# Hybrid attention trunk on eight cores: VectorE, ScalarE and GpSimd orders remade, transposed softmax weights split bank by bank

## The chip, the cores and the metric

One Trainium2 chip, all 8 of its cores, one launch. Each core runs the same program on its own data. The metric is the device time in microseconds (us) of the slowest core. Engines are named as in the profile: PE is TensorE, DVE is VectorE, ACT is ScalarE, POOL is GpSimd, and SP (SyncE) issues the DMAs.

## The reference, cut to what matters

One layer over 16 meta tokens and 1024 tokens of width 1024, in float32:

```python
hn = rmsnorm(h, mix_norm_g)
q, k, v, f_logit, conf_a, conf_gate, sc_b, sc_c, sc_u = split(hn @ w_in)
log_f = log_sigmoid(f_logit + b_forget); c = cumsum(log_f)
s = q k^T / 8 + c_q - c_k, causal                       # 8 heads of 64
attn = softmax(s) @ v
conf = silu(layernorm(dwconv31(conf_a * sigmoid(conf_gate)) + b)) @ w_conf_pw + b
sc   = sc_b * dwconv3(sc_c * sc_u)
h = h + concat(attn, conf, sc) @ w_out
h = h + relu(rmsnorm(h, mlp_norm_g) @ w_mlp1)**2 @ w_mlp2
out = rmsnorm(h, final_norm_g)[16:]
```

## The kernel before, in words

Each core computes 128 own query tokens and, for them, the keys and values of all tokens up to its last one, laid out as 1044 tokens (9 tiles of 116, or 3 chunks of 348; missing ones are masked). No core talks to another. Every float32 product is done as three fp32r products of parts: an operand is split into a rounded `hi` part (made by ACT as a copy with rounding) and a `lo` part (the rest, made by DVE or POOL as a subtraction), and the helper `three` issues hi·hi, hi·lo and lo·hi. So nearly everything that PE reads is first touched by ACT, then by DVE or POOL.

The order of each engine is written out by hand, one block per engine, with semaphores between them. What matters here, in the order of time:

- **Loading and values** (0 to about 52 us). x is split piece by piece; PE makes the values v of 9 token tiles (`values`) and the queries (`queries`, four ring entries). Squares of x are summed by DVE (`add_squares`, L940), turned to root mean squares by PE (`ssq`), ACT (`std`, L642) and DVE. ACT then loads another function table (L645), scales six value tiles (`value_hi`, L622), splits entry 4 and evacuates the queries (L657). DVE makes `diag` (L989), which PE needs to spread the scale over all partitions (`spread_rstd`, L1451).
- **The ring** of first weights: entries of 128x1024, loaded by SP into `raw`, split by ACT (`stream` on ACT, L594, into `w_hi`) and by DVE (`stream` on DVE, L922) or POOL (`split_ring`, L526, for the entries in `POOL_RING`) into `w_lo`. `w_hi` and `w_lo` have two places, so an entry is split only after the one two before it is used. `CONF_E`, `SC_E`, `K_E` say which entry serves which unit.
- **Units of the projections** (`FILL`): banks 6 and 7 of PSUM in turn; a unit waits until the one two before it is read. Conformer gates (`gate_sum`, `gate_rms`, `gated` on DVE, `gate_exp` on ACT), then the 31 taps of the depthwise convolution: channels 0 to 127 on DVE (`conv_taps`, L1045), channels 128 to 255 on POOL (L561, L563, after `glu_done` 2). The short convolution runs on POOL.
- **Log of the forget gate**: DVE and ACT in turn (L1077 to L1096), nine transposes by PE (L1502), a copy out of PSUM and a cumulative sum on DVE (L1125, L1135), `c_neg` with the padding (L1137), and rows of `kb` and `aug_base` in hi and lo parts (L1143 to L1149). `queries_aug` (L1154) multiplies out eight query tiles.
- **Attention**, head by head: `scores` (PE, L1547 to L1553), `row_max` (DVE, L1178), `exp` (ACT, L732), `transpose_weights` (PE, 9 transposes over 3 banks, L1560), `weights_hi` (ACT, one instruction over 3 banks, L741), `weights_lo` (DVE, one instruction, L1184), `weigh` (PE, 9 products, L1568), `out_sum` (DVE, L1195). Two heads share no banks, and the keys of the next pair (`keys`, three units each, evacuated by `key_evac` L1106, split by `key_hi` L711/L713, `key_again` L724, `key_lo` L1115/L1117) are made between them.
- **Output projection and MLP**: 36 loads of 1 MB (`in_w`), each split by ACT (`split_hi2`, L824) and by DVE (`split_lo2`, L1210) or POOL (L519, loads 0 and 11). Five raw places: a load is issued when the one that held its place is split. Load 2 follows POOL's split of load 0; loads 4 and 5 follow unit sc12; the load of h follows the last transposed weights.

Of the kernel before, what the change touches and what calls it, by code (L numbers as in the profile page):

```python
# [68 lines left out]
ROW_HI, ROW_LO = 64, 96  # L69
# [7 lines left out]
PW_E = 14  # L77
N_E = 19
# [9 lines left out]
POOL_RING = (6, 9, 14, 16, 17, 18)  # L88
# [30 lines left out]
FILL = ["ssq", "q", "bc2", "qt", "conf00", "conf01", "bc0", "sc00", "conf10", "bc1", "conf11", "sc01", "k0c0", "k0c1", "k0c2", "sc02",  # L119
# [5 lines left out]
def build(nc, xt, x_own, par, consts, pad, w_v, w_1, w_2, g_fin, out):  # L125
    with ExitStack() as ctx:
# [15 lines left out]
        def sem(name):  # L142
# [87 lines left out]
        row_kind = sb("row_kind", [2 * HEADS, 3], F32)  # L230
# [68 lines left out]
        lf_act, lf_dve, lft_done, lft_evac, aug_step, aug_set, aug_sel, aug_ready = (sem(n) for n in (  # L299
            "lf_act", "lf_dve", "lft_done", "lft_evac", "aug_step", "aug_set", "select_set", "aug_ready"))  # L300
# [133 lines left out]
        def _(sp):  # L434
# [32 lines left out]
            for i in range(2):  # L467
                sp.dma_start(pad_row[HEADS * i:HEADS * (i + 1), :], pad).then_inc(s_pad, 16)
# [18 lines left out]
            sp.wait_ge(t_done, HEADS)  # L487
# [11 lines left out]
        def _(pool):  # L499
# [79 lines left out]
            split_ring(SC_E[1, 2])  # L579
# [7 lines left out]
        def _(act):  # L587
# [48 lines left out]
            for e in range(1, 4):  # L636
                stream(e)
# [62 lines left out]
            stream(11)  # L700

# [13 lines left out]
            def key_again(hd):  # L715
# [94 lines left out]
            def split_hi2(m, parts=slice(None)):  # L810
# [8 lines left out]
                elif m == 3:  # L819
                    act.wait_ge(t_done, HEADS)  # L820
# [97 lines left out]
        def _(dve):  # L918
# [54 lines left out]

            add_squares(5, 1)
# [827 lines left out]
```

## Time and profile before

| | us |
|---|---|
| time, median of 2 runs | 304.84 (304.47 to 305.22) |
| the profiled execution's own time | 304.2 |
| its span, slowest core (core 3) | 302.4 |
| spans of all cores | 300.0 to 302.4 |
| mean granted TensorE clock, cores | 0.977 to 0.988 of full speed |
| busy share PE, DVE, ACT, POOL | 92%, 77%, 62%, 25% |

The span runs from the first to the last instruction of a core; the time of the execution is 1.8 us longer. A matmul that follows another closely overlaps it, so PE's idle time, not its busy share, tells where PE stood. All rows are of core 3 unless a row's view names another.

### The profile page before, as it was taken

The page shows a single profiled execution, that of the slowest core. Times are in us where ns is not written, and L with a number is a line of the kernel's source. Part 1 is how long each engine was busy: PE and PEld are TensorE (multiplying, and loading weights), DVE is VectorE, ACT ScalarE, POOL GpSimd, SP SyncE. Part 2 cuts the span into 40 slices and gives each one's busy share as a digit, 9 for nine tenths or more (in the row PEclk, how much of TensorE's full clock was granted, in tenths as well). Part 3 has the DMA queues.
Part 4 walks back from the last instruction along what each step waited for, and adds up shares of the span by engine and source line. Part 5 has one row for each costly group of instructions (what it writes and reads, how often), then busy time and mean ns, then how long its engine had stood idle before and what let it go on. Part 6 is the DMA issues. An engine that isn't in the chain of part 4 may idle for free.

```text
span 302.4 us, 4379 instructions; the slowest of 8 cores (300.0 to 302.4 us)
## 1 busy us (share of the span) xinstructions
PE 278.0 (92%) x1673; PEld 247.1 (82%) x1673; DVE 232.4 (77%) x300; ACT 188.3 (62%) x252; POOL 75.8 (25%) x101
## 2 busy tenths in 40 slices
PE   6999989899999788898899789889999999999992
PEld 6999978799999787897899678767788887787771
DVE  2899961949689999768866567899587878877764
ACT  2689824842331634715846968689776877785833
POOL 0000001020305988888203776000420000000000
PEclk9999999799999999799999999999999999999998
DMA  6999063034046112002262069999999999999901
GB/s 170 294 309 313 13 177 102 9 129 141 0 104 180 37 39 72 2 0 69 67 202 81 2 208 292 319 335 283 320 338 343 342 347 341 349 334 343 333 38 69
DMA packets 11861, 56.33 MB, mean 186 GB/s; under 512 B 1456, under 2 KB 2608, under 8 KB 7232
## 3 DMA queue, kind: packets, MB, share of 16 engines
q1 hardware_dynamic: 11840, 56.05, 57.8%
q8 instruction: 13, 0.21, 0.3%
q14 instruction: 8, 0.07, 0.1%
HBM read 55.52 MB, written 0.52 MB: 185 GB/s over the span
## 4 chain that ended last, share of the span: by engine, by line
DVE 30%; PE 28%; DMA 22%; ACT 8%; issue 7%; POOL 3%; SPq 1%; DVEq 0%; ACTq 0%; POOLq 0%
DMA raw_r<-in_w 11%; DVE slot L1210 6%; PE ps L1361 6%; DMA raw_x<-in_w 6%; PE ps L1362 6%; PE ps L1363 6%; DMA x_raw<-in_xt 5%; ACT slot L824 3%; DVE x_raw L940 3%; DVE w_lo L922 3%; PE ps L1458 2%; PE ps L1560 2%; POOL w_lo L526 2%; PE ps L1568 2%; DVE dw L1045 2%
## 5 line engine op out<-in xcount | busy, mean ns | idle before, releaser
L1210 DVE TENSOR_TENSOR slot<-raw_r,slot 128x2048 fp32r<-128x2048 f32 (+1 forms) x23 | 48.1, 2103 | 7.2 <-ACT slot L824 7.2
L824 ACT ACTIVATE slot<-raw_r 128x2048 fp32r<-128x2048 f32 (+1 forms) x23 | 40.3, 1767 | 9.9 <-DMA raw_r<-in_w 9.5
L1361 PE MATMUL ps<-wv_hi,x 128*116 128x256 f32 (+1 forms) x144 | 43.0, 298 | 1.6 <-DVE x L954 1.6
L1363 PE MATMUL ps<-wv_hi,x 128*116 128x256 f32 (+1 forms) x144 | 41.9, 291 | 0.0
L1362 PE MATMUL ps<-wv_lo,x 128*116 128x256 f32 (+1 forms) x144 | 41.9, 291 | 0.0
L1210 DVE TENSOR_TENSOR slot<-raw_x,slot 128x2048 fp32r<-128x2048 f32 x13 | 30.7, 2360 | 7.1 <-ACT slot L824 7.1
L824 ACT ACTIVATE slot<-raw_x 128x2048 fp32r<-128x2048 f32 x15 | 28.7, 1915 | 9.6 <-DMA raw_x<-in_w 9.6
L1361 PE MATMUL ps<-x,w_hi 128*128 128x348 f32 x96 | 31.7, 331 | 1.9 <-DVE w_lo L922 1.1
L594 ACT ACTIVATE w_hi<-raw 128x1024 fp32r<-128x1024 f32 x19 | 20.0, 1056 | 18.1 <-PE ps L1363 11.8
L1362 PE MATMUL ps<-x,w_hi 128*128 128x348 f32 x96 | 30.9, 321 | 0.0
L1363 PE MATMUL ps<-x,w_lo 128*128 128x348 f32 x96 | 30.7, 320 | 0.0
L1361 PEld LDWEIGHTS ps<-wv_hi,x 128*116 128x116 f32 x144 | 26.9, 187 | 2.3 <-issue 1.9
L1362 PEld LDWEIGHTS ps<-wv_lo,x 128*116 128x116 f32 x144 | 27.0, 187 | 0.4
L526 POOL TENSOR_TENSOR w_lo<-raw,w_hi 128x1024 fp32r<-128x1024 f32 x6 | 15.3, 2549 | 47.1 <-ACT w_hi L594 47.0
L1363 PEld LDWEIGHTS ps<-wv_hi,x 128*116 128x116 f32 x144 | 26.9, 187 | 0.0
L1361 PE MATMUL ps<-slot,hn_hi 128*128 128x512 f32 x64 | 25.9, 404 | 1.0 <-DVE slot L1210 0.6
L1361 PE MATMUL ps<-slot,at_hi 128*128 128x512 f32 x64 | 26.1, 408 | 0.4 <-DVE at_lo L1317 0.3
L1363 PE MATMUL ps<-slot,at_lo 128*128 128x512 f32 x64 | 25.3, 396 | 0.0
L1362 PE MATMUL ps<-slot,hn_hi 128*128 128x512 f32 x64 | 25.3, 395 | 0.0
L1363 PE MATMUL ps<-slot,hn_lo 128*128 128x512 f32 x64 | 25.3, 395 | 0.0
L1362 PE MATMUL ps<-slot,at_hi 128*128 128x512 f32 x64 | 25.3, 395 | 0.0
L561 POOL TENSOR_TENSOR conf<-glu,prm 128x128 f32<-128x128 f32 x31 | 17.1, 553 | 13.2 <-DVE glu L1026 10.8
(210 smaller groups left out, 661.1 us busy)
## 6 DMA issues: line engine op xcount, KB each, us to landing
raw_r<-in_w SPq DMA_DIRECT2D x21, 1024.0 KB, 10.9
raw_x<-in_w SPq DMA_DIRECT2D x15, 1024.0 KB, 10.2
raw<-in_w SPq DMA_DIRECT2D x19, 512.0 KB, 4.2
x_raw<-in_xt SPq DMA_DIRECT2D x8, 290.0 KB, 11.1
x_raw<-in_xt SPq DMA_DIRECT2D x8, 232.0 KB, 7.8
raw<-in_w_v SPq DMA_DIRECT2D x3, 520.0 KB, 8.1
raw<-in_w_v SPq DMA_DIRECT2D x2, 260.0 KB, 4.2
h<-in_x_own SPq DMA_DIRECT2D x1, 512.0 KB, 10.4
```

The source lines that it names most:

```text
L526: nc.gpsimd.tensor_tensor(w_lo[:, e % 2, :], raw[:, raw_slot(WV + e), 0:D], w_hi[:, e % 2, :].bitcast(F32), ALU.subtract).then_inc(ring_lo ...
L561: nc.gpsimd.tensor_tensor(tap[:, k % 2, :], glu[1][:, k:k + P], w, ALU.mult).then_inc(tap_done, 1)
L594: nc.scalar.activation(w_hi[:, e % 2, :], raw[:, raw_slot(n), 0:D], ACT.Copy).then_inc(ring_hi, 1)
L824: nc.scalar.activation(slot2[m % SLOT2][:, 0, c], raw2[raw2_slot(m)][:, c], ACT.Copy).then_inc(hi2_done, 1)
L922: nc.vector.tensor_tensor(w_lo[:, e % 2, :], raw[:, raw_slot(WV + e), 0:D], w_hi[:, e % 2, :].bitcast(F32), ALU.subtract).then_inc(ring_lo, 1)
L940: nc.vector.tensor_tensor(acc[:, c], acc[:, c], x_raw[:, k, c], ALU.add).then_inc(acc_done, 1)
L1045: nc.vector.scalar_tensor_tensor(dst, glu[0][:, k:k + P], w, dst, ALU.mult, ALU.add).then_inc(conv_step[0], 1)
L1210: nc.vector.tensor_tensor(t[:, 1, c], raw2[raw2_slot(m)][:, c], t[:, 0, c].bitcast(F32), ALU.subtract).then_inc(lo2_done, 1)
L1361: nc.tensor.matmul(dst, stat[0], mov[0], start=first, stop=False)
L1362: nc.tensor.matmul(dst, stat[0], mov[1], start=False, stop=False)
L1363: return nc.tensor.matmul(dst, stat[1], mov[0], start=False, stop=last)
L1458: nc.tensor.matmul(dst[:, 0:2 * n], w[0][:, c], tokens[:, :, k, :], start=k == 0, stop=False)
```

## The change

1. **Query and gate stage.** ACT and DVE split ring entry 1 right after entry 0, ahead of `value_raw(3)`, `squares_of` and `add_squares(6, 1)`. DVE makes `diag` ahead of `value_lo(0)`.
2. **Conformer first.** Entries 6 and 7 are now the second conformer half (both on POOL), 8 and 9 the short convolution's (both on DVE), entry 18 moves from POOL to DVE. PE's units change order with them. `gated(1)` and so POOL's 31 taps come before the log of the forget gate; DVE's own taps are spread 8, 4, 4, 3, 4, 8 instead of 10, 10, 5, 6.
3. **Padding and forget rows.** `c_neg` (L1137) is gone: signs are put into `row_kind`, the padding is written by ACT as rows of `kb` of its own (a third padding DMA of 33 KB), `aug_base` gets ones there by POOL, `select` adds a third block. The PSUM copy `lf_t` and the eight `aug_q` products go from DVE to ACT (`query_rows`).
4. **Weights bank by bank.** `transpose_weights`, `weights_hi`, `weights_lo` and `weigh` go bank by bank in the order 2, 0, 1, with a semaphore step for each: three instructions of 116x384 instead of one of 116x1152 on ACT and on DVE.
5. **Orders around them.** The norm's logarithm goes behind `exp(3)` on ACT, its statistics on DVE are parted from its last step; `mixed_hi(0)` and `mixed_lo(0)` go ahead of `stream(15)`; `weights_hi(5)` goes ahead of `stream(17)` and `split_hi2(0)`; on DVE `key_lo(3, (2,))` goes ahead of `mixed_lo(1)`, and `short_lo(0)` and `stream(18)` follow `short_evac(1, 0)`.

```diff
-CONF_E = {(0, 0): 4, (0, 1): 5, (1, 0): 7, (1, 1): 8}
-SC_E = {(0, 0): 6, (0, 1): 9, (0, 2): 11, (1, 0): 16, (1, 1): 17, (1, 2): 18}
+CONF_E = {(0, 0): 4, (0, 1): 5, (1, 0): 6, (1, 1): 7}
+SC_E = {(0, 0): 8, (0, 1): 9, (0, 2): 11, (1, 0): 16, (1, 1): 17, (1, 2): 18}
+PT_BANKS = (2, 0, 1)
-POOL_RING = (6, 9, 14, 16, 17, 18)
+POOL_RING = (6, 7, 14, 16, 17)
...
 # ACT
             stream(0)
+            stream(1)
+            value_raw(3)
             for n in (2, 1):
                 squares_of(len(PIECES) - n)
-            value_raw(3)
...
             stream(11)
+            act.wait_ge(s_pad, 48)
+            act.wait_ge(aug_set, 1)
+            nc.scalar.activation(kb[ROW_HI:ROW_PAD + HEADS, :], pad_row[:, :], ACT.Copy).then_inc(pad_set, 1)
+            act.wait_ge(lft_done, 1)
+            nc.scalar.activation(three_chunks(lf_t[:, :]), ps[0:2 * HEADS, 0:NC3, 0:CH], ACT.Copy).then_inc(lft_evac, 1)
...
             def weights_hi(hd):
-                act.wait_ge(t_done, hd + 1)
-                if hd:
-                    act.wait_ge(pv_done, hd)
-                nc.scalar.activation(pt[0:TW, 0, :].rearrange("p (b c) -> p b c", b=NC3), ps[0:TW, 3 * s:3 * s + 3, 0:3 * P],
-                                     ACT.Copy).then_inc(pthi_done, 1)
+                for n, b in enumerate(PT_BANKS):
+                    act.wait_ge(t_done, NC3 * hd + n + 1)
+                    if hd and n == 0:
+                        act.wait_ge(pv_done, hd)
+                    nc.scalar.activation(pt[0:TW, 0, 3 * P * b:3 * P * (b + 1)], ps[0:TW, 3 * (hd % 2) + b, 0:3 * P], ACT.Copy).then_inc(pthi_done, 1)
...
-            stream(17)
-            split_hi2(0)
             weights_hi(5)
+            stream(17)
             key_hi(3, (2,))
             mixed_hi(1)
+            split_hi2(0)
+            key_again(7)
             stream(18)
-            key_again(7)
...
 # DVE
-            stream(7)
-            conv_taps(range(CONF_K // 3))
-            value_lo(7)
-            short_evac(0, 0)
+            conv_taps(range(8))
             gate_sum(1, 0)
             stream(8)
-            conv_taps(range(CONF_K // 3, 2 * CONF_K // 3))
+            value_lo(7)
             gate_sum(1, 1)
             gate_rms(1)
+            gated(1)
+            conv_taps(range(8, 12))
+            stream(9)
+            short_evac(0, 0)
+            conv_taps(range(12, 16))
             stream(10)
             value_lo(8)
...
-            mixed_lo(1)
             key_lo(3, (2,))
+            mixed_lo(1)
+            out_sum(5)
             short_evac(1, 0)
-            out_sum(5)
+            short_lo(0)
+            stream(18)
             row_max(7)
...
 # PE
             spread_rstd(0)
-            values(7)
-            short_conv(0, 0)
+            values(7, range(KT // 2))
             conformer(1, 0)
+            values(7, range(KT // 2, KT))
+            conformer(1, 1)
             spread_rstd(1)
             values(8, range(KT // 2))
-            conformer(1, 1)
+            short_conv(0, 0)
             values(8, range(KT // 2, KT))
...
             def weigh(hd):
-                pe.wait_ge(ptlo_done, hd + 1)
-                for t in range(NT):
+                for n, b in enumerate(PT_BANKS):
+                    pe.wait_ge(ptlo_done, NC3 * hd + n + 1)
+                    for t in range(3 * b, 3 * b + 3):
```

## Rows read from the trace of the kernel before

**Rows 1.** The page: busy us, share of the span and instructions of each engine

```profile
PE 278.0 (92%) x1673; PEld 247.1 (82%) x1673; DVE 232.4 (77%) x300; ACT 188.3 (62%) x252; POOL 75.8 (25%) x101
```

**Rows 2.** Timeline of PE, instructions that followed a wait: start, duration, [idle, releaser]

```profile
40.25 0.50 PE L1361 MATMUL ps<-w_hi,x 128*128 128x512 f32 x1 [0.82 <-DVE w_lo L922]
...
54.27 0.82 PE L1451 MATMUL ps<-diag,ones 116*128 116x348 f32 x2 [1.79 <-DVE diag L989]
...
103.86 0.40 PE L1361 MATMUL ps<-x,w_hi 128*128 128x348 f32 x1 [1.05 <-DVE w_lo L922]
...
108.85 0.43 PE L1547 MATMUL ps<-k_ev,q_h 128*128 128x348 f32 x1 [0.93 <-DVE k_ev L1115]
...
122.16 1.09 PE L1568 MATMUL ps<-pt,v_sp 116*128 116x256 f32 x7 [2.31 <-DVE pt L1184]
...
143.83 0.39 PE L1568 MATMUL ps<-pt,v_sp 116*128 116x256 f32 x1 [1.05 <-DVE pt L1184]
...
148.36 0.43 PE L1361 MATMUL ps<-x,w_hi 128*128 128x348 f32 x1 [0.83 <-DVE mix_lo L1200]
...
172.13 1.09 PE L1568 MATMUL ps<-pt,v_sp 116*128 116x256 f32 x7 [2.15 <-DVE pt L1184]
```

**Rows 3.** Windows: length, busy us (instructions) PE PEld DVE ACT POOL, PEclk, DMA share, GB/s

```profile
123.30:126.70 3.40, 3.40 (x17) 3.40 (x15) 2.49 (x5) 3.21 (x4) 3.01 (x6) 0.50 0.02 5
...
123.30:148.30 25.00, 23.07 (x149) 21.88 (x147) 19.69 (x30) 14.14 (x21) 19.40 (x34) 0.93 0.07 22
```

**Rows 4.** Timeline of ACT: table load, queries, softmax weights, rows of kb

```profile
50.16 1.28 ACT L645 ACT_TABLE_LOAD   x1
...
56.13 0.69 ACT L657 ACTIVATE q_tok<-ps,rstd_q 128x512 f32<-128x512 f32 x1
...
117.43 1.11 ACT L741 ACTIVATE pt<-ps 116x1152 fp32r<-116x1152 f32 x1
...
124.25 1.08 ACT L724 ACTIVATE kb<-k_ev 64x1044 fp32r<-64x1044 f32 x1
```

**Rows 5.** Timeline of DVE and of POOL around 80 us, and of DVE at 114

```profile
80.42 2.48 DVE L1045 SCALAR_TENSOR_TENSOR dw<-glu,prm,dw 128x128 f32<-128x128 f32 x1
82.83 0.34 DVE L1045 SCALAR_TENSOR_TENSOR sc<-glu,prm,sc 128x128 f32<-128x128 f32 x1
...
114.12 0.56 DVE L1045 SCALAR_TENSOR_TENSOR sc<-glu,prm,sc 128x128 f32<-128x128 f32 x1
...
80.34 2.42 POOL L526 TENSOR_TENSOR w_lo<-raw,w_hi 128x1024 fp32r<-128x1024 f32 x1 [11.78 <-ACT w_hi L594]
```

**Rows 6.** Timeline of DVE: forget chain (first, last of ten), scan, later steps

```profile
87.90 0.23 DVE L1077 TENSOR_TENSOR lf<-f_raw,rstd 116x72 f32<-116x72 f32 x1
...
91.07 0.31 DVE L1096 TENSOR_TENSOR lf_out<-lf,prm 116x144 f32<-116x144 f32 x1
...
96.23 2.32 DVE L1135 TENSOR_TENSOR_SCAN c_t<-lf_t 16x1044 f32<-16x1044 f32 x1
...
98.59 1.26 DVE L1137 SCALAR_TENSOR_TENSOR c_neg<-c_t,pad_row 16x1044 f32<-16x1044 f32 x1
...
102.51 1.20 DVE L922 TENSOR_TENSOR w_lo<-raw,w_hi 128x1024 fp32r<-128x1024 f32 x1
...
116.14 0.51 DVE L1106 TENSOR_TENSOR k<-ps,rstd_bc 128x348 f32<-128x348 f32 x1
116.68 1.86 DVE L1154 TENSOR_SCALAR aug_q<-aug_base,select 64x128 fp32r<-64x128 f32 x6
...
120.75 1.36 DVE L1184 TENSOR_TENSOR pt<-ps,pt 116x1152 fp32r<-116x1152 f32 x1
```

**Rows 7.** Timeline of POOL and of DVE in stage G

```profile
170.47 4.57 POOL L519 TENSOR_TENSOR slot<-raw_x,slot 128x2048 fp32r<-128x2048 f32 x1
...
173.46 2.69 DVE L1117 TENSOR_TENSOR k_od<-k,k_od 64x1044 fp32r<-64x1044 f32 x1
```

**Rows 8.** Timeline of ACT, the last split of an MLP weight

```profile
289.51 2.01 ACT L824 ACTIVATE slot<-raw_r 128x1024 fp32r<-128x1024 f32 x2 [1.37 <-DMA raw_r<-in_w]
```

More of the change, by code:

```diff
@@ L466, in _ @@
             sp.wait_ge(v_done, NT)
-            for i in range(2):
+            for i in range(3):
                 sp.dma_start(pad_row[HEADS * i:HEADS * (i + 1), :], pad).then_inc(s_pad, 16)
@@ L632, in _ @@
             stream(0)
+            stream(1)
+            value_raw(3)
             for n in (2, 1):
                 squares_of(len(PIECES) - n)
-            value_raw(3)
-            for e in range(1, 4):
-                stream(e)
+            stream(2)
+            stream(3)
             act.wait_ge(ready, 1)
@@ L684, in _ @@
             gate_exp(0)
+            stream(8)
             value_hi(7)
+            gate_exp(1)
             rms_columns(1)
-            stream(8)
             stream(9)
             stream(10)
-            gate_exp(1)
             value_hi(8)
@@ L700, in _, with query_rows @@
             stream(11)
+            act.wait_ge(s_pad, 48)
[3 more added lines that the diff above has]
+            nc.scalar.activation(three_chunks(lf_t[:, :]), ps[0:2 * HEADS, 0:NC3, 0:CH], ACT.Copy).then_inc(lft_evac, 1)
+            def query_rows(heads):
+                act.wait_ge(aug_step, 7)
+                act.wait_ge(select_set, 1)
+                for hd in heads:
+                    nc.scalar.activation(aug_q[HD:P, hd, :], aug_base[HD:P, :], ACT.Copy, scale=select[HD:P, hd:hd + 1]).then_inc(aug_ready, 1)
             def key_hi(p, parts):
@@ L780, in _ @@
             exp(2)
+            query_rows((4, 5))
+            key_hi(2, (0,))
+            weights_hi(2)
+            exp(3)
             act.wait_ge(ln_step, 3)
@@ L972, in value_lo @@
                                                ALU.mult, ALU.subtract).then_inc(v_evac, 1)
+            stream(0)
             add_squares(5, 1)
-            stream(0)
+            stream(1)
             add_squares(6, 1)
             add_squares(7, 1)
-            for e in range(1, 4):
-                stream(e)
+            stream(2)
+            stream(3)
             dve.wait_ge(std_done, 2)
@@ L1144, in _ @@
-            nc.vector.tensor_tensor(own_lo[:, :], c_neg[:, OWN0:TOK], own_hi[:, :].bitcast(F32), ALU.subtract).then_inc(aug_step, 1)
+            nc.vector.tensor_tensor_scan(c_t[:, :], lf_t[:, :], lf_t[:, :], 0.0, ALU.add, ALU.bypass).then_inc(aug_step, 1)
+            minus_key, is_query, is_key, minus_query = (row_kind[:, i:i + 1] for i in range(4))
+            hi_rows, lo_rows = (slice(r, r + 2 * HEADS) for r in (ROW_HI, ROW_LO))
+            dve.wait_ge(aug_step, 1)
+            dve.wait_ge(aug_set, AUG_SET)
@@ L1145, in _ @@
+            nc.vector.tensor_scalar(aug_base[hi_rows, :], own_hi[:, :].bitcast(F32), is_query, is_key, ALU.mult, ALU.add).then_inc(aug_step, 1)
+            dve.wait_ge(aug_step, 6)
+            nc.vector.tensor_scalar(aug_base[lo_rows, :], own_lo[:, :], minus_query, is_key, ALU.mult, ALU.add).then_inc(aug_step, 1)
             key_evac(0, 2)
+            key_lo(0, (0,))
             stream(12)
-            link(nc.vector.scalar_tensor_tensor(kb[lo_rows, :], c_neg[:, :], is_key, kb[hi_rows, :].bitcast(F32), ALU.mult, ALU.subtract), 2)
@@ L1157, in _, with norm_statistics @@
             short_evac(0, 2)
-            dve.wait_ge(aug_sel, 1)
-            queries_aug(range(1))
-            key_lo(0, (0, 1, 2))
-            def layer_norm():
+            key_lo(0, (2,))
+            def norm_statistics():
                 b = bank("lnt")
@@ L1240, in _ @@
             out_sum(2)
+            mixed_lo(0)
             stream(15)
-            mixed_lo(0)
             key_lo(2, (2,))
@@ L1267, in _ @@
             out_sum(4)
-            short_lo(0)
             weights_lo(5)
             row_max(6)
+            key_lo(3, (2,))
             mixed_lo(1)
-            key_lo(3, (2,))
+            out_sum(5)
             short_evac(1, 0)
-            out_sum(5)
+            short_lo(0)
+            stream(18)
             row_max(7)
```

119 lines of the change are left out of this document (53 added, 66 removed).

## The prediction

> **What bounds the kernel now.** I read the page first: PE is busy 92% of the span, DVE 77%, ACT 62% [rows 1]. The change takes no matmul away, so it can only give back PE's idle time and the time in which PE ran at a low clock. The second view is therefore PE's timeline, for the instructions that followed a wait [rows 2]. By stage, on core 3: A (to 50 us) 0.82 at 40.25; B (50 to 64) 1.79 at 54.27; C (64 to 91.5) nothing; D (to 110) 1.05 and 0.93; E (to 127) 2.31 at 122.16; F (to 148.4) 1.05 and 0.83; G (to 180) 2.15 at 172.13. These eight are 10.9 us, and DVE's result ends every one of them. The third view is the windows: from 123.3 to 126.7 the granted clock was 0.50, that is 1.2 GHz instead of 2.4, right after the wait of 2.31 [rows 2, 3]. PE worked through those 3.4 us at half speed, so the stretch cost 1.7 us. Behind 201 us the MLP waits for loads: ACT's last split began 1.37 us after ACT was free, when its DMA landed [rows 8].
>
> **The change part by part**, against the profiled execution's own 304.2 us (span 302.4 and 1.8 around it), 0.6 below the median of the runs.
>
> *A.* Entry 1 was split behind two sums of squares. With it ahead of them, DVE has it some 1.5 us sooner, more than the wait of 0.82 [rows 2]. What moves behind it (value_raw(3), the squares) is needed only by the queries and by ssq later. **-0.8**; between 0 and -1.0, for core 3's wait is not the longest of the cores.
>
> *B.* `diag` no longer waits for ACT's table load (50.16 to 51.44, [rows 4]) and value_hi(0). The 1.79 at 54.27 goes. PE is then free from 54.27 - 1.79 = 52.5; it spreads one chunk and makes 18 matmuls of tile 6, some 2.4 us at full clock, so to 54.9, and then transposes the queries, which ACT evacuates at 56.13 to 56.82, behind the table load, six value tiles and stream(4), none of which moves [rows 4]. PE waits there 2.0 us instead. Before, it reached the same place later because it had waited and run slowly. **0**; between -1.8, if the clock stays up, and +0.3.
>
> *C.* The order of units changes, not their sum. POOL gets entries 6 and 7, one after the other at 2.42 each [rows 5]; I find both done 1.5 us or more before PE. POOL's 62 tap instructions wait for `glu` 1, which DVE made after the forget chain, so behind 91.4 [rows 6]; now it is made right after the gates of the second half, which I place near 80.3. The taps were beside the scan; now they are beside DVE's own taps and the forget chain.
>
> *What POOL does to DVE.* A DVE tap issued at 80.42 took 2.48 us while POOL's split ran from 80.34 to 82.76; the next took 0.34 [rows 5]. With POOL's small taps beside it a DVE tap took 0.56 [rows 5]. In G, k_od took 2.69, ending only after POOL's 4.57 us instruction had ended at 175.04 [rows 7]. So a DVE instruction with two SBUF inputs stands until POOL's running one is over, and I price it so: +0.22 for a small one, the rest of POOL's instruction for one behind a split. The Trainium skill's "SBUF — State Buffer", section "Who interferes with whom", says the same as a rule: the shared port pair is an exclusive lock, and issue order decides who blocks. It speaks against this change, which puts POOL's taps beside DVE's longest serial chain. By that rule, the trace agrees; without it, the sum would be that of rival 1.
>
> *D.* The forget chain is ten DVE instructions from 87.90 to 91.38, seven with two SBUF inputs, and PE took its result with no wait [rows 6]. POOL's taps are now beside it: 7 x 0.22 = 1.5 us, and PE waits that long at 91.5 (bounds 0 and 3.5, if each instruction meets a whole POOL tap). ACT meanwhile writes the padding and then copies `lf_t`, two passes of 1044 columns at 1.08 each [rows 4], behind stream(11), so the scan starts near 95.7 instead of 96.23. `c_neg`, 1.26, is gone [rows 6]. But w_lo(12), which ended the wait of 1.05, now stands behind the low rows of kb (one pass like `c_neg`, 1.26), two short ones (0.4 each, below the one-bank 0.51) and the first part of key_lo (696 columns, 0.8 by the 1.20 of 1024) [rows 6]: 103.7 - 0.5 - 1.26 + 2.9 = 104.9. PE starts keys(1, 0) there, 1.0 us later than before, and then finds its scores operands ready, so that the 0.93 is saved. **0**; between -2.0, if POOL and DVE don't meet, and +2.0.
>
> *E.* Weights_lo(0) ended at 122.1. DVE loses six query products (1.86) and two taps (2 x 0.56) ahead of it, and gains the price of three pieces. A piece of one bank lies between a third of 1.36 and the 0.51 of a one-bank read [rows 6]; I take 0.5, so +0.2 a head on DVE. On ACT it is likewise between 0.37 and 0.51 against 1.11 [rows 4], +0.3 a head. Result 122.1 - 1.9 - 1.1 + 0.2 = 119.3; PE is there at 119.85. The 2.31 goes. Late next are the rows of kb: PE ends k1c2 at 119.85, and then follow 0.5 on DVE and on ACT half a pass and two whole ones of 1.08 [rows 4], that is to 123.0; PE, with weigh(0), nine transposes and three products between (1.1 to 1.2, 1.1 and 0.4), wants them at 122.4. **-1.7**; between -2.3 and -1.0.
>
> *F.* The norm moves behind exp(3), so weigh(2) no longer waits; mixed_lo(0) is ready before PE, but then w_lo(15) is last, and PE waits 0.7 for it. 1.05 + 0.83 - 0.7: **-1.2**; between -1.9 and 0.
>
> *G.* The wait of 2.15 was ACT's: split_hi2(0) stood ahead of weights_hi(5). It is turned round and weigh(5) starts at once. Then short_conv(1, 1) waits for mixed_lo(1), which is now behind key_lo(3, (2,)); that stands behind POOL's split of entry 17 (about 169.4 to 171.8) and ends near 172.9, so PE starts at 173.3, where it started before. Next, POOL splits load 0 for 4.57 us, from 172.5 to 177.1; short_lo(0) and w_lo(18) on DVE have two SBUF inputs and stand until then, and PE waits for w_lo(18) to 178.5, as before [rows 7]. **0**; between -2.2 and +1.
>
> *Clock.* Core 3 had two slow stretches, after 1.79 and after 2.31. B keeps one. E loses its cause, but D and G now hold waits of 1.5 to 2.2. I let one take the other's place: **0**, between -1.7 and +3.4.
>
> *Queues.* The third padding DMA is one issue on SP ahead of entries 11 to 13. Load 2 follows POOL's split of load 0, whose end moves from 175.04 to 177.1 on the scale of PE's work, so the loads start 2.1 us less early than PE gains; loads 4 and 5 and h follow PE. I take it that the gaps of the DMA between 175 and 200 hide it.
>
> Sum: -0.8 - 1.7 - 1.2 = -3.7, and 304.2 - 3.7 = **300.5 us**.
>
> **The rivals.**
>
> 1. *G pays.* If short_lo(0) and stream(18) get in before POOL's split, or short_conv(1, 1) is ready when PE is, the 2.15 of G is saved, and without that wait no slow stretch replaces E's: 300.5 - 2.15 - 1.7 = 296.7. For it: one exchange of ACT's order removes the wait's cause. Against it: the 2.69 and the 4.57 of [rows 7].
> 2. *POOL's taps in C and D cost more than they free: slower.* Between 80.3 and 93 DVE has 8 taps, 2 splits and the 7 of the chain beside POOL. If each loses a whole POOL instruction, about 0.5 instead of 0.22, that is 17 x 0.28 = 4.8 us more, first on w_lo(10), which has 0.1 us to spare, then on the forget gate, and nothing behind takes it up. 300.5 + 4.8 = 305.3. It decides from a wait of about 5 us at 91.5. Against it: the tap of DVE at 114.12 took 0.56 beside POOL's, not 0.8 [rows 5].
> 3. *The loads pace.* If the DMAs had no room, the end would come only 3.7 - 2.1 = 1.6 us sooner: 302.6. For it: ACT waits for loads to the last one [rows 8]. Against it: loads 4, 5 and all that follow are issued by work that PE leads.
> 4. *The split by banks does nothing.* It starts weigh at most 1.11 - 0.37 = 0.7 us sooner a head, and only where ACT's copy is what ends last; E and G are won by order. Then the sum is the forecast's, for I gave it no gain of its own.
>
> **How the numbers follow.** Forecast (with 4) 0.53, rival 1 0.22, rival 2 0.10, rival 3 0.15. The range runs from 297.2 (part of rival 1) to 304.0 (short of rival 2). Two per cent of 304.84 is 6.1 us, about what a measurement of this kernel can tell from no change: faster than 298.7 holds most of rival 1 and a little of the forecast, 0.25; slower than 310.9 would need rival 2 and three slow stretches, 0.03; the rest, 0.72, lies within.
>
> **What would show it.** Right: no wait at 40, none at L1451, a wait of about 2 us at the query transposes (L1483); one of 1 to 2 us ahead of the nine transposes of the forget gate; DVE's chain L1077 to L1096 about 5 us long; no wait ahead of weigh(0), weigh(2) and weigh(5); about 2 us ahead of both short_conv(1, 1) and short_conv(1, 2), with POOL's 4.57 us instruction over DVE's w_lo(18). Wrong: w_lo(18) done before POOL's split ends (rival 1); keys(0, 0) waiting for w_lo(10) (rival 2); more waits of ACT for loads, with PE idle in the MLP by over 2 us (rival 3); an end before 297 or behind 304.

## The result and the profile after

The changed kernel took **301.24 us** (median, 300.0 at the lowest) where the kernel before took 305.53 in the same call: ratio 0.985, 95% interval 0.982 to 0.988. The forecast was 300.5, from 297.2 to 304.0. The profiled execution took 300.0 us. Some executions of these kernels had cores at a lower clock and took 310 to 327 us: the medians count them, the ratios do not, and in one experiment below, e8_mixed_first, all six were such, so its time is not compared.

The page's first line, to be read against [rows 1], and the spans of three cores with their mean granted clock:

```profile
PE 276.4 (93%) x1673; PEld 247.8 (83%) x1673; DVE 233.7 (78%) x307; ACT 194.6 (65%) x278; POOL 72.6 (24%) x104
```

```profile
core 0: 293.7 us, clock 0.992
...
core 3: 298.2 us, clock 0.971
...
core 7: 298.2 us, clock 0.977
```

PE's work is the same 1673 matmuls. ACT and DVE have more instructions, the pieces of one bank among them, and ACT has 6.3 us more work. The slowest core went from 302.4 to 298.2, and core 0 from 301.9 to 293.7: the time is that of the slowest, so it shows the smaller of these gains.

PE's timeline on core 3, instructions that followed a wait (start, duration, [idle, releaser]), the answer to [rows 2]:

```profile
8.17 0.53 PE L1368 MATMUL ps<-wv_hi,x 128*116 128x256 f32 x1 [2.76 <-DVE x L970]
...
56.39 0.30 PE L1490 MATMUL ps<-const_sb,q_tok 128*128 128x128 f32 x1 [1.74 <-ACT q_tok L659]
...
90.57 0.36 PE L1510 MATMUL ps<-const_sb,lf_out 116*16 116x116 f32 x2 [1.51 <-DVE lf_out L1114]
...
103.11 0.40 PE L1368 MATMUL ps<-x,w_hi 128*128 128x348 f32 x1 [2.01 <-DVE w_lo L938]
...
122.88 0.43 PE L1559 MATMUL ps<-kb,aug_q 128*128 128x348 f32 x1 [0.71 <-ACT kb L736]
...
143.82 0.40 PE L1368 MATMUL ps<-x,w_hi 128*128 128x348 f32 x1 [1.26 <-DVE w_lo L938]
...
168.43 0.59 PE L1465 MATMUL ps<-x_sc,w_hi 128*128 128x260 f32 x1 [1.92 <-DVE mix_lo L1206]
```

Six of the eight waits of [rows 2] are gone: nothing at 40, at `diag`, ahead of the first scores, or ahead of weigh(0), weigh(2) and weigh(5). Two places still wait. keys(1, 0) waits for w_lo(12), by 2.01 where it was 1.05, and keys(3, 0) by 1.26 for w_lo(15), where it was 0.83 for mixed_lo(0). With the four new ones these are 9.2 us between the first x and 180 us. Over the eight cores, PE's waits between 5 us and the start of the MLP's first product went from a mean of 15.8 to 12.7 us, and that product starts at 193.5 instead of 198.9.

The windows on core 3 (length, busy us of PE, PEld, DVE, ACT, POOL, granted clock, DMA share, GB/s), beside [rows 3]:

```profile
7.90:11.30 3.40, 3.13 (x14) 3.17 (x15) 2.99 (x8) 2.22 (x5) 0.00 (x0) 0.50 0.98 293
52.00:58.00 6.00, 4.26 (x34) 3.90 (x33) 5.94 (x11) 6.00 (x12) 0.00 (x0) 1.00 0.00 0
102.90:106.30 3.40, 3.19 (x12) 3.22 (x13) 2.56 (x4) 2.07 (x4) 3.09 (x5) 0.58 0.51 153
167.50:175.00 7.50, 6.57 (x28) 6.32 (x29) 7.08 (x8) 5.30 (x6) 4.57 (x1) 0.55 0.05 9
```

The stretch at 1.2 GHz behind 55 us, which six of the eight cores had before, is on none. Half speed now comes at 8 us (four cores), 103 (three of these) and 166 to 175 (all eight). Its sum ahead of the MLP is nearly the old one, 7.7 us a core against 7.2.

POOL's taps lie over the forget chain. DVE's timeline, three of its instructions, and POOL's below it; [rows 6] had the first at 0.23 and the last at 0.31:

```profile
84.99 0.30 DVE L1095 TENSOR_TENSOR lf<-f_raw,rstd 116x72 f32<-116x72 f32 x1
...
88.91 0.44 DVE L1109 TENSOR_TENSOR lf<-lf,lf 116x72 f32<-116x72 f32 x1
...
89.91 0.51 DVE L1114 TENSOR_TENSOR lf_out<-lf,prm 116x144 f32<-116x144 f32 x1
```

```profile
88.86 0.40 POOL L563 TENSOR_TENSOR conf<-glu,prm 128x128 f32<-128x128 f32 x1
89.34 0.45 POOL L565 TENSOR_TENSOR dw<-dw,conf 128x128 f32<-128x128 f32 x1
...
167.90 4.57 POOL L521 TENSOR_TENSOR slot<-raw_x,slot 128x2048 fp32r<-128x2048 f32 x1 [0.95 <-ACT slot L840]
```

The chain is 5.4 us long, from 3.5. In stage G, DVE's short_lo(0) (`mix_lo<-sc,mix_hi`) stood until POOL's 4.57 us were over (167.90 + 4.57 = 172.47):

```profile
169.02 3.60 DVE L1210 TENSOR_TENSOR mix_lo<-sc,mix_hi 128x128 fp32r<-128x128 f32 x1
172.55 1.21 DVE L938 TENSOR_TENSOR w_lo<-raw,w_hi 128x1024 fp32r<-128x1024 f32 x1
```

The wait for w_lo(18) behind it was 0.74 to 0.77 on five cores and none on the other three. On core 0:

```profile
171.09 0.36 PE L1465 MATMUL ps<-x_sc,w_hi 128*128 128x260 f32 x1 [0.76 <-DVE w_lo L938]
```

### The profile page after: what moved, and what is told of

It reads as the page before. It is cut to its first block, busy times and chain, and to the rows that moved or that the text cites. A ratio compares the mean times of both kernels' runs of the same rounds, so it can differ in the third digit from the quotient of the medians.

```text
span 298.2 us, 4419 instructions; the slowest of 8 cores (293.7 to 298.2 us)
## 1 busy us (share of the span) xinstructions
PE 275.4 (92%) x1673; PEld 246.6 (83%) x1673; DVE 233.3 (78%) x307; ACT 194.4 (65%) x278; POOL 72.8 (24%) x104
## 4 chain that ended last, share of the span: by engine, by line
PE 37%; DMA 23%; DVE 21%; ACT 10%; issue 7%; SPq 0%; ACTq 0%; DVEq 0%
DMA raw_r<-in_w 11%; PE ps L1368 10%; PE ps L1369 10%; PE ps L1370 10%; DMA raw_x<-in_w 6%; DVE slot L1216 6%; DMA h<-in_x_own 4%; ACT slot L840 3%; DVE w_lo L938 2%; PE ps L1569 2%; DMA x_raw<-in_xt 2%; PE ps L1465 1%; DVE mix_lo L1210 1%; ACT w_hi L595 1%; ACT v_sp L623 1%
## 5 line engine op out<-in xcount | busy, mean ns | idle before, releaser
L1368 PE MATMUL ps<-wv_hi,x 128*116 128x256 f32 (+1 forms) x144 | 42.4, 294 | 2.5 <-DVE x L970 2.5
L1370 PE MATMUL ps<-wv_hi,x 128*116 128x256 f32 (+1 forms) x144 | 41.3, 287 | 0.0
L1369 PE MATMUL ps<-wv_lo,x 128*116 128x256 f32 (+1 forms) x144 | 41.3, 287 | 0.0
L1368 PE MATMUL ps<-x,w_hi 128*128 128x348 f32 x96 | 32.3, 337 | 3.0 <-DVE w_lo L938 3.0
L1369 PE MATMUL ps<-x,w_hi 128*128 128x348 f32 x96 | 31.5, 328 | 0.0
L1370 PE MATMUL ps<-x,w_lo 128*128 128x348 f32 x96 | 31.4, 327 | 0.0
L595 ACT ACTIVATE w_hi<-raw 128x1024 fp32r<-128x1024 f32 x19 | 20.0, 1061 | 13.7 <-PE ps L1466 7.2
L1368 PEld LDWEIGHTS ps<-wv_hi,x 128*116 128x116 f32 x144 | 26.4, 183 | 3.0 <-issue 2.6
L1369 PEld LDWEIGHTS ps<-wv_lo,x 128*116 128x116 f32 x144 | 26.3, 183 | 0.4
L1370 PEld LDWEIGHTS ps<-wv_hi,x 128*116 128x116 f32 x144 | 26.3, 183 | 0.0
L528 POOL TENSOR_TENSOR w_lo<-raw,w_hi 128x1024 fp32r<-128x1024 f32 x5 | 12.0, 2407 | 40.9 <-ACT w_hi L595 40.9
L1368 PEld LDWEIGHTS ps<-x,w_hi 128*128 128x128 f32 x96 | 18.6, 194 | 3.3 <-issue 3.3
```

Of the source, the lines that this page charges most:

```text
L528: nc.gpsimd.tensor_tensor(w_lo[:, e % 2, :], raw[:, raw_slot(WV + e), 0:D], w_hi[:, e % 2, :].bitcast(F32), ALU.subtract).then_inc(ring_lo ...
L595: nc.scalar.activation(w_hi[:, e % 2, :], raw[:, raw_slot(n), 0:D], ACT.Copy).then_inc(ring_hi, 1)
L1368: nc.tensor.matmul(dst, stat[0], mov[0], start=first, stop=False)
L1369: nc.tensor.matmul(dst, stat[0], mov[1], start=False, stop=False)
L1370: return nc.tensor.matmul(dst, stat[1], mov[0], start=False, stop=last)
```

## The experiments

Ratios are to the kernel before, which ran beside each on the same chip; its median was 307.12 us with the first four kernels, 304.46 with e5, e7, e8 and e9, and 305.67 with the last four. So times of different calls are compared by ratio, and the changed kernel's own 0.985 [0.982, 0.988] was measured in yet another call.

### What the split by banks is worth

**e1_one_piece**: the changed kernel, weights copied and subtracted in one piece.

```
-                for n, b in enumerate(PT_BANKS):
-                    act.wait_ge(t_done, NC3 * hd + n + 1)
...
+                nc.scalar.activation(pt[0:TW, 0, :]..., ps[0:TW, 3 * s:3 * s + 3, 0:3 * P], ACT.Copy).then_inc(pthi_done, 1)
```

> The changed kernel, but weights_hi and weights_lo are again one instruction each over three banks (the order of the transposes by banks stays). Theory (the order of the engines brought the gain, the split by banks nothing of its own): within 0.5 us of the changed kernel, near 301; no wait ahead of weigh(0), as DVE's one piece ends 0.4 us before PE is there. Rival (the split by banks is what lets weigh start in time): weigh(0), weigh(2) and others wait 0.5 to 1.0 us each, the time is 1.5 to 3 us longer, near 303 to 304.

Measured: 302.19 us, ratio 0.986 [0.980, 0.991]. No wait came back ahead of weigh(0), weigh(2) or weigh(5); the wait ahead of short_conv(1, 1) was 2.12 instead of 1.92.

**e2_banks_alone**: the kernel before with the split and the bank order, and no other order changed.

```
+PT_BANKS = (2, 0, 1)
...
-                pe.wait_ge(ptlo_done, hd + 1)
-                for t in range(NT):
+                for n, b in enumerate(PT_BANKS):
+                    pe.wait_ge(ptlo_done, NC3 * hd + n + 1)
+                    for t in range(3 * b, 3 * b + 3):
```

> The kernel before with the split by banks alone (order 2, 0, 1), nothing else changed. Theory of the prediction (at most 0.7 us a head and only where ACT's copy ends last): the three waits of PE for pt (2.31, 1.05, 2.15) shrink by less than 0.9 each, together by 1 to 2.5 us; the time is 0 to 1.5 us shorter, 304 to 305.5. Rival (the split alone does what the change brought): 4 us shorter, near 301.5.

Measured: 308.37 us, ratio 1.004 [1.001, 1.007]. PE's timeline on core 3:

```profile
121.99 1.55 PE L1570 MATMUL ps<-pt,v_sp 116*128 116x256 f32 x9 [1.47 <-DVE pt L1184]
126.13 0.74 PE L1551 MATMUL ps<-kb,aug_q 128*128 128x348 f32 x3 [0.58 <-ACT kb L725]
142.55 1.55 PE L1570 MATMUL ps<-pt,v_sp 116*128 116x256 f32 x9 [0.42 <-DVE pt L1184]
148.01 0.43 PE L1361 MATMUL ps<-x,w_hi 128*128 128x348 f32 x1 [1.06 <-DVE mix_lo L1200]
```

The waits for pt did shrink, 2.31 to 1.47, 1.05 to 0.42 and 2.15 to 0.70, which is 2.9 us, more than the 1 to 2.5 expected. But PE now waits longer for what stands behind the pieces: on core 3 0.58 for kb (none before), 1.06 and another 0.73 for mix_lo (0.83 in one), 1.17 for k_od (0.63). The MLP's first product started at 199.2, no sooner than 198.9, and the time, expected 0 to 1.5 us shorter, was 0.4% longer. With e1, whose interval holds the changed kernel's ratio: the gain is that of the other points of the change, and what the split adds to them is too small to see here.

### The two moves whose worth was put at nothing

**e3_taps_late**: POOL's first tap also waits for the end of the forget chain.

```
             pool.wait_ge(glu_done, 2)
+            pool.wait_ge(lf_dve, 10)
```

> The changed kernel, but POOL's first tap also waits for the last step of the forget chain (lf_dve 10), as in effect before. Theory (two SBUF inputs on DVE stand while POOL's instruction runs): the ten steps of the chain take 3.5 us again instead of 5.4, PE's wait of 1.5 ahead of the forget transposes is gone, and the taps of POOL end some 9 us later and then lengthen DVE's last taps, so that the whole is between 1 us shorter and 1 us longer than the changed kernel. Rival (the chain is long for another reason): it stays at 5.4 us and the wait at 1.5.

Measured: 303.85 us, ratio 0.990 [0.985, 0.995]. The chain was 3.5 us long again, its instructions back at their old sizes, and PE took its result with no wait (DVE's timeline, core 3):

```profile
84.94 0.22 DVE L1096 TENSOR_TENSOR lf<-f_raw,rstd 116x72 f32<-116x72 f32 x1
...
87.57 0.23 DVE L1110 TENSOR_TENSOR lf<-lf,lf 116x72 f32<-116x72 f32 x1
...
88.11 0.31 DVE L1115 TENSOR_TENSOR lf_out<-lf,prm 116x144 f32<-116x144 f32 x1
```

Nothing was won by it. The taps now fell beside DVE's scan and splits, w_lo(12) came later, and the wait for it was 2.1 to 3.8 us instead of 1.7 to 2.0. So the 1.5 us at the forget gate are real and are POOL's, but the place behind it was late by DVE's queue, and took back what was given.

**e4_diag_late**: value_lo(0) ahead of `diag` on DVE, as before the change.

```
+            value_lo(0)
             dve.wait_ge(s_const, 16)
...
-            value_lo(0)
```

> The changed kernel, but DVE makes value_lo(0) ahead of diag again. Theory of the prediction (stage B costs the same either way): PE waits 1.8 ahead of spread_rstd and 0.3 or less ahead of the query transposes, with conformer(0, 0) starting within 0.3 us of the changed kernel's place where the clock stays up; the slow stretch at 55 us comes back on most cores, as before, and costs 1.7 us on those. So the time is 0 to 2 us longer, 301 to 303. Rival (the place of the wait does not matter for the clock): no slow stretch near 55 on any core, time as the changed kernel's.

Measured: 302.55 us, ratio 0.987 [0.980, 0.993]. PE's timeline on core 3 has the wait of before, in place of the one at L1490:

```profile
55.01 0.82 PE L1458 MATMUL ps<-diag,ones 116*128 116x348 f32 x2 [1.79 <-DVE diag L1005]
```

The stretch at half speed near 55 us came back on two cores of eight, not on six. So the wait's place explains it at most in part, and what set it off in the kernel before stays open. What it costs can be read: from PE's product for the sums of squares (`ssq`) to conformer(0, 0) were 13.66 us on the six cores without it and 15.17 on the two with it, where the changed kernel took 13.55 on all eight. The order alone is worth 0.1 us, the stretch 1.5.

### Which wait is made by which queue

**e5_queries_early**: ACT evacuates the queries ahead of two value tiles and entry 4.

```
             value_hi(3)
-            value_hi(4)
-            value_hi(5)
-            stream(4)
...
             nc.scalar.activation(q_tok[:, :], ps[:, bank("q"), :], ACT.Copy, scale=rstd_q[:, :]).then_inc(q_evac, 1)
+            value_hi(4)
+            value_hi(5)
+            stream(4)
```

> ACT evacuates the queries ahead of value_hi(4), value_hi(5) and stream(4). My theory (the queue of ACT makes the wait): the wait of 1.74 at L1490 goes, and since PE's next work (tile 6 with entry 4) then comes as much earlier, up to 0.5 of it may come back as a wait for w_lo or x parts. Stage B ends 1.2 to 1.7 us sooner, the entry to the MLP 1.2 to 1.7 sooner, the end 0.5 to 1.7 sooner: 299.7 to 300.7 beside 301.2 for the changed kernel. Rival (values are late next): L1368 or L1374 waits for x_lo of tiles 4 or 5 by 1.5 or more, and the time stays at 301.2.

Measured: 299.61 us, ratio 0.983 [0.979, 0.987]. The 1.74 is gone; 0.62 for `aug_q` stands on some cores at 61 us. The MLP's first product started at 193.5 as a mean, no sooner than in the changed kernel, but these cores had 9.8 us at half speed ahead of it against 7.7. From `ssq` to conformer(0, 0) the four cores with no half-speed stretch at 49 us took 11.62 us, for 13.55 in the changed kernel, and the four with one 13.2: the move is worth 1.9 us there, and the clock took most of it back on half of the cores. The ratio's interval overlaps the changed kernel's, so a gain in the time is not shown.

**e6_w12_first**: the split of entry 12 ahead of key_lo(0, (0,)) on DVE.

```
-            key_lo(0, (0,))
             stream(12)
+            key_lo(0, (0,))
             key_lo(0, (1,))
```

> stream(12) stands ahead of key_lo(0, (0,)) on DVE, the changed kernel else. Theory (the wait of 1.7 to 2.0 ahead of keys(1, 0) is DVE's order, key_lo in front): it falls by the length of that instruction, 0.9 to 1.0, to 0.75 to 1.1, and nothing waits for key_lo(0) in its place; the slow stretch at 103 us on four of the cores is seen on fewer. End 0.7 to 1.1 sooner, 300.1 to 300.5, or up to 1.7 more on cores that lose the slow stretch. Rival (the split is late by its landing or by ACT): the wait stays at 1.7 to 2.0 and the end at 301.2.

Measured: 298.94 us, ratio **0.978** [0.973, 0.982]. The wait fell to 0.75 (1.0 on cores 5 and 6), shorter by about 1.0, close to the 1.08 us of the instruction that had stood in front; nothing waited for key_lo(0, (0,)) in its place, and no core had the half-speed stretch at 103 us. The MLP began 1.1 us sooner, at 192.4.

**e7_split0_dve**: DVE, not POOL, splits load 0, behind stream(18).

```
-POOL_LO = (0, 11)
+POOL_LO = (11,)
...
             stream(18)
+            split_lo2(0)
             row_max(7)
```

> The split of load 0 (POOL, 4.57 us) is made by DVE, behind stream(18). Theory of the lock (a DVE instruction with two SBUF inputs stands until POOL's running one is over): short_lo(0), 3.60 us in the changed kernel's profile, takes 0.25 to 0.35, w_lo(18) is ready 3.3 us sooner, and the wait ahead of short_conv(1, 2), 0.8 to 2.3 us, is gone on every core; the split takes DVE 2.2 to 2.7 us ahead of row_max(7), and up to 1 us comes back as a wait for the softmax. End 0 to 1.5 us sooner, 299.7 to 301.2. Rival (short_lo(0) is slow by itself, by its shape or by PSUM): it stays at 3 us or more, the wait stays, and with 2.4 us more on DVE the end is 1 to 2.4 us later, 302.2 to 303.6.

Measured: 301.04 us, ratio 0.987 [0.982, 0.992]. DVE's timeline on core 3:

```profile
166.68 0.28 DVE L1209 TENSOR_TENSOR mix_lo<-sc,mix_hi 128x128 fp32r<-128x128 f32 x1
167.63 1.22 DVE L937 TENSOR_TENSOR w_lo<-raw,w_hi 128x1024 fp32r<-128x1024 f32 x1 [0.67 <-ACT w_hi L594]
168.77 2.28 DVE L1215 TENSOR_TENSOR slot<-raw_x,slot 128x2048 fp32r<-128x2048 f32 x1
```

The same instruction on the same operands: 0.28 us where it had been 3.60, with POOL's out of the way, and no wait ahead of short_conv(1, 2) on any core. The lock is shown, and so is its price. The time did not move. DVE took on 2.28 us, and ahead of the MLP PE now waited for other results: 0.9 for `sc_s` on four cores, 0.8 to 1.3 for `o_tok` on three, 0.7 to 1.3 for `h` on four. The MLP's first product came at 192.4, 1.1 us sooner, but the stretch behind it rose from a mean of 102.9 to 103.8.

**e8_mixed_first**, and once more as **e8b_mixed_again**: mixed_lo(1) ahead of key_lo(3, (2,)) on DVE.

```
+            mixed_lo(1)
             key_lo(3, (2,))
-            mixed_lo(1)
             out_sum(5)
```

> mixed_lo(1) stands ahead of key_lo(3, (2,)) on DVE. My theory: the wait of 1.92 ahead of short_conv(1, 1) was made by DVE's order alone: it falls to 0 to 0.3. POOL's 4.57 us split stays, so the wait ahead of short_conv(1, 2), 0.8 to 2.3 on core 3 and 0, grows by 1.2 to 1.9 to 2.0 to 4.2, and the sum of the two is the same within 0.7: the end stays within 0.7 of 301.2. Rival (the two waits are separate costs): the second stays as it was and the end is 1.5 to 1.9 us sooner, 299.3 to 299.7.

> The kernel of e8_mixed_first once more. There four cores of a run ran with a granted clock of 0.81 from 183 us on and ended at 308.8 to 310.1, the others at 294.7 to 299.7. If the order brings the low clock about (a wait of 3.7 us ahead of short_conv(1, 2), the longest of any kernel here), it comes back in all runs. If it was the chip's state at the time, there are runs in which all cores end at 295 to 300, as theory and rival of the order have it.

Measured: 311.79 us the first time, which is not compared; 301.26 us the second time (two executions, on another chip), ratio 0.986 [0.979, 0.992], with no core at 0.81. In the first, four or six cores of every execution had a mean clock of 0.885 to 0.917, and in the trace cores 0, 1, 6 and 7 were at 0.81 from 183 us to the end. So the order does not bring the low clock about by itself; why all six executions had it the first time stays open. PE and DVE on core 3, second time:

```profile
171.27 0.56 PE L1465 MATMUL ps<-x_sc,w_hi 128*128 128x260 f32 x1 [3.67 <-DVE w_lo L938]
```

```profile
166.19 3.81 DVE L1210 TENSOR_TENSOR mix_lo<-sc,mix_hi 128x128 fp32r<-128x128 f32 x1
```

The wait of 1.92 fell to 0.59 (now for POOL's w_lo), and the next grew to 3.67; together 4.3, as 1.92 + 2.33 = 4.25 on core 5 of e6, which reached the place at full clock:

```profile
171.39 0.36 PE L1465 MATMUL ps<-x_sc,w_hi 128*128 128x260 f32 x1 [2.33 <-DVE w_lo L938]
```

Two waits of one stage, and one cause: POOL's instruction of 4.57 us ends when it ends. The rival of separate costs fell by the waits; the time alone, with an interval of 0.7% to either side, could not tell.

### All four moves, and what the MLP gives back

**e9_all_orders** is e5, e6, e7 and e8 in one.

> Four moves together: the queries early on ACT, stream(12) ahead of key_lo(0, (0,)), mixed_lo(1) ahead of key_lo(3, (2,)), and load 0 split by DVE. If PE's waits set the end: 1.74 at the queries, 0.7 to 1.1 at w_lo(12), 1.92 and 0.8 to 2.3 in the last stage go, 5.2 to 7 us of waits, of which 1 to 2 come back elsewhere: the entry to the MLP is 3.5 to 5.5 us sooner and so is the end, 295.7 to 297.7. Rival (the loads of the MLP pace the rest once the entry comes sooner): the entry is 3.5 to 5.5 us sooner but the MLP takes 2 to 4 us longer, with waits of ACT or DVE for DMA and of PE for slot, and the end is 299 to 300.5.

Measured: 298.56 us, ratio **0.981** [0.977, 0.984]. The MLP's first product starts at 190.3 as a mean, 3.2 us sooner than in the changed kernel and less than the 3.5 expected at the least: 1.1 us of the wait for w_lo(18) was left, and waits of 0.9 for `sc_s`, up to 1.5 for `o_tok` and up to 1.4 for `h` had come, as in e7. Behind it the mean goes from 102.9 to 104.1 us, so that the cores end 1.9 us sooner as a mean and the slowest 1.4 (296.8 against 298.2).

**e10_fewer_bytes** is e9 with half the columns of nine loads of MLP weights left out, **e11_before_fewer** the kernel before with the same.

```
-                sp.dma_start(raw2[raw2_slot(m)], w_2[m]).then_inc(s_raw2[raw2_slot(m)], 16)
+                c = slice(0, D) if m >= 10 and m % 3 == 1 else slice(0, 2 * D)
+                sp.dma_start(raw2[raw2_slot(m)][:, c], w_2[m][:, c]).then_inc(s_raw2[raw2_slot(m)], 16)
```

> The four moves together (as e9), and of nine of the 32 loads of MLP weights behind the tenth (entries 10, 13 to 34) only half the columns are fetched, 4.5 MB less of some 38; the other half of the buffer keeps what an earlier load left, and all the arithmetic stays. At the 343 GB/s of the stream that is 13 us of DMA time. Theory (the loads pace the MLP): in e9 the stretch from the entry to the end is 104.1 us as a mean of the cores, with 2.2 of PE's waits; with room on the DMAs the waits of ACT and DVE for raw_r and raw_x go, PE's waits fall under 0.8, the stretch falls to 101.5 to 102.7, and the end comes 1.4 to 2.6 sooner than e9: 296.0 to 297.2. Rival (PE paces and the DMAs only look full): stretch and end as in e9, 298.2 to 299.0.

> The kernel before with the same nine loads halved (half the columns not fetched, all arithmetic kept). There the stretch behind the entry is 102.4 us with 1.0 of PE's waits, so if the loads pace it too it falls by 0.4 to 1.0: end 0.4 to 1.0 sooner, ratio to before 0.9967 to 0.9987. If PE alone paces: ratio 1.000 within 0.0015. If the loads were the whole bound (last landing plus 12.7 us on every core), the end would come 5 us or more sooner, ratio under 0.984.

Measured: e10 295.51 us, ratio 0.967 [0.963, 0.972]; e11 303.07, ratio 0.991 [0.988, 0.995]. ACT's waits behind 190 us on core 3 (total, times, longest), first e9, then e10:

```profile
ACT slot L839 <- DMA raw_x<-in_w: 10.9, 9, 1.8
ACT slot L839 <- DMA raw_r<-in_w: 8.3, 9, 1.6
```

```profile
ACT slot L840 <- DMA raw_r<-in_w: 4.7, 4, 1.5
ACT slot L840 <- DMA raw_x<-in_w: 2.2, 5, 0.8
```

And the window from 196 to 280 us on core 3, e9 and e10 (columns as above):

```profile
196.00:280.00 84.00, 82.15 (x365) 64.95 (x364) 66.08 (x35) 65.12 (x51) 4.61 (x1) 1.00 1.00 342
```

```profile
196.00:280.00 84.00, 83.90 (x378) 67.66 (x377) 68.83 (x37) 65.19 (x53) 4.88 (x1) 1.00 0.86 279
```

With 4.5 MB less to fetch, PE makes 378 matmuls in that window where it made 365, at the same clock (this core had begun the MLP at 190.8 in e9 and at 188.8 in e10). The stretch behind the MLP's first product is 101.0 us instead of 104.1 in e10, and 100.53 instead of 102.35 in e11, where it is 100.4 to 100.8 on every core: close to PE's own length, with 0.4 us of waits left. So the loads cost 1.8 us in the kernel before and 3.1 in e9. For the changed kernel, of which no such version was run, 102.9 less 100.5 gives an estimate of 2.3. The loads pace part of the MLP. They are not the whole bound: e11 gained 2.6 us by its ratio (0.0086 of 305.67), more than the 0.4 to 1.0 expected, and under the 5 of a whole bound. e10, 3.1 us sooner than e9 by the medians of two calls, also gained more than the 1.4 to 2.6 expected.

That an MLP which begins sooner loses more is not shown. e5, e7 and e9 were measured in one call. e5 began at 193.5, 5.4 us ahead of the kernel before, and took 102.2 us, no longer than that kernel; e7 began at 192.4 and took 103.8, e9 at 190.3 and took 104.1. What goes with the length is how much was still to be fetched when the MLP began: 30.5 MB in e5 and 31.2 in e7 and e9 (transfers that start behind its first product, means of the cores). At the 342 GB/s of e9's window the 0.7 MB between them are about 2 us, an estimate, for 1.6 and 1.9 measured. In the changed kernel the four cores that began last (194.4 to 195.0) had 31.0 to 31.2 MB left and took 102.7 to 103.8 us, the others 30.3 to 30.7 MB and 102.0 to 102.8. No run moved the loads alone, so this stays argued; and e1 to e4, in another call, took 103.4 to 104.3 us with 30.1 to 30.8 MB, so lengths are best compared within a call.

## Why the prediction was right, and where it was not

It gave -3.7 us. The profiled executions differ by 4.2 (304.2 and 300.0), the medians of one call by 4.3, and 305.53 x 0.985 leaves 4.6. The time, the range and most of the waits were right. The sum was close partly by luck, as its steps show. The table has how many us sooner than in the kernel before PE started the same work, beside the forecast's own running sum.

| PE's first product of | forecast | core 3 | mean of eight cores |
|---|---|---|---|
| conformer(0, 0), behind A and B | 0.8 | 2.2 | 2.4 |
| scores(0), behind C and D | 0.8 | 0.3 | 1.6 |
| weigh(0), behind E | 2.5 | 2.8 | 4.2 |
| weigh(3), behind F | 3.7 | 4.6 | 5.3 |
| the output projection, behind G | 3.7 | 4.1 | 5.4 |
| the MLP | 3.7 | 4.3 | 5.5 |
| the end | 3.7 | 4.2 | 5.0 |

On core 3, B gave 1.4 us more than forecast, C and D took 1.9 that were put at nothing (a part of it by the half-speed stretch at 103 us), E and F gave 1.4 more, and G took 0.5. Most of this cancels.

- *The eight waits.* They leave out 2.7 us of core 3's: 0.50 at 100.7, then 0.63, 0.28 and 0.50 between 176 and 179, and 0.82 at 191.6. In the changed kernel only 0.44, ahead of 187, is left of these places.
- *A, -0.8.* On core 3 the wait at 40 is gone, as stated; four other cores still have 0.3 to 1.1 near 38.
- *B, 0.* The wait moved to the queries and was 1.74 for the 2.0 given. The order alone was worth nothing, as stated: `ssq` to conformer(0, 0) is 13.55 us now and was 13.65 on three cores of the kernel before. But on its other five cores it was 15.2, with the half-speed stretch behind 54 us, and in the changed kernel that stretch was gone on all eight. **This term was mis-sized**: I let the moved wait keep the slow stretch, and it did not. e4 shows that the order alone doesn't decide it.
- *POOL and DVE.* 1.5 us at the forget gate, 1.51 measured, and here two errors met. The chain grew by 1.95 us: 1.57 on the seven instructions priced, and 0.39 on two TENSOR_SCALARs that were priced at nothing. But DVE began the chain 2.9 us sooner and PE came to it 2.5 us sooner, and that hid the other 0.4. e3 and e7 show the cause by taking it away: 5.4 to 3.5 us for the chain, 3.60 to 0.28 for short_lo(0). The Trainium skill's "SBUF — State Buffer", section "Who interferes with whom", has the port pair that DVE and GpSimd share as an exclusive lock, held for the whole instruction; here the trace agrees, with 3.60 against 0.28.
- *D, 0.* Between the forget gate and keys(1, 0) PE took 12.5 us on core 3 (90.57 to 103.11), by my sum 11.9 (104.9 less 93.0). The scan took 2.50 for 2.32, the rows of kb 1.47 for 1.26, key_lo 1.08 for 0.8, w_lo(12) 1.31 for 1.20: each a little longer than I took, 0.8 together. Two of these prices came from other instructions although the kernel before had the same ones: the low rows of kb were 1.33 there, and k_ev 64x696 was 1.16. e6 shows that the order of two DVE instructions there is worth a wait of 1.0.
- *E, -1.7.* The 2.31 went; kb came late next, with 0.71 for the 0.6 given. The three pieces of a head took 1.49 together on DVE, as taken, and 1.25 on ACT, where 1.4 was taken.
- *F, -1.2.* Of the waits only 0.6 went: w_lo(15) was waited for by 1.26, not 0.7.
- *G, 0.* The first wait was 1.92 ahead of short_conv(1, 1), as forecast, with POOL's 4.57 over short_lo(0). The second, given as about 2 us, was 0.74 to 0.77 on five cores and none on three, since all eight ran at half speed there and reached the place later. Cores that came at full clock, in e3 to e6, waited 2.33. So the mechanism held and its size was masked by the clock.
- *Clock, 0.* As a mean of the cores the sum held, 7.2 and 7.7 us at half speed. Core 3, for which the term was written, had two stretches before (6.8 us) and four now (13.7 us). That this cost so little was not foreseen: behind 166 us half speed uses up time in which PE would have waited for DVE (second wait 2.33 at full clock, 0 to 0.8 here).
- *Queues.* "The gaps of the DMA hide it" was too kind. On core 3 POOL's split of load 0 ended at 172.5, 2.6 us sooner than before, where the MLP began 4.3 sooner. The stretch behind the MLP's first product grew by 0.5 us as a mean, with the DMAs 99 to 100% busy until the last load.

Of the rivals, *G pays* fell: both waits of G came, and where e7 took the second away, others took its place. *POOL's taps cost more* fell: 0.2 an instruction, not 0.5, and w_lo(10) was ready. *The loads pace* is true in part: it had 2.1 us of the gain lost behind the start of the MLP, and 0.5 were. *The split by banks does nothing* is what e1 found, within its interval of 0.6% to either side, and e2 adds that alone it costs 0.4%.

Best of the versions tried are e6 and e9, at 0.978 and 0.981; their intervals overlap, and neither was run beside the changed kernel itself.

## What to carry to other kernels

Price a moved instruction by what will then be late next in the same queue: of the waits taken away here most came back, one or two places on, and one of them (w_lo(12), 1.05 to 2.01) larger. Where an in-order helper engine holds a shared resource for microseconds, look for the short instruction of the critical queue that falls under it (3.60 us for 0.28), but move the long one only where someone has room for it. And before counting a gain up to the end, look at the last stage's transfers: when they are full, an earlier entry may count in full only if the loads start as much earlier (argued here, not tested).

## What was not expected of the hardware

A DVE instruction with a single tensor operand in SBUF also stood under POOL's. On core 3, beside POOL's split of 2.43 us that began at 66.94:

```profile
67.10 2.37 DVE L1038 TENSOR_SCALAR sig<-sig 128x158 f32<-128x158 f32 x1 [0.40 <-ACT sig L673]
```

The same at 76.67 us, with POOL idle, took 0.24. I had priced only instructions with two SBUF inputs. In the forget chain the two TENSOR_SCALARs were likewise 0.35 and 0.44 beside POOL's taps, and 0.20 each in e3. The Trainium skill's "SBUF — State Buffer", section "Who interferes with whom", lists tensor_scalar among the operations that can contend with GpSimd for the shared pair of ports, on conditions for their operands; the trace agrees, with 2.37 against 0.24.

The granted clock differs between cores of one run that do the same work. In the changed kernel the four cores with half speed at 8 us ended at 297.2 to 298.2, the four without at 293.7 to 296.1; they had also waited longer for the first x (2.5 to 2.8 us against 1.6 to 1.7), and no run parts the two. Mostly half speed there came behind a first wait for x of 2 us or more, but not only: in e7 core 7 had it behind 1.78, and core 5 with the same 1.78 did not. Which core is the slowest went with both.
